# RMS norms with the root applied behind the products instead of in the turned columns

### What does this kernel compute?

```python
def rms_norm_2(x, g):
    y = x * lax.rsqrt(jnp.mean(x * x, -1, keepdims=True) + EPS)
    return y * g
def swiglu(h, wg, wu, wd):                       # wg, wu: 1024 x 2816, wd: 2816 x 1024
    return (jax.nn.silu(h @ wg) * (h @ wu)) @ wd
for l in range(2):
    x = x + 0.5 * swiglu(rms_norm_2(x, ffn1_norm[l]), ffn1_wg[l], ffn1_wu[l], ffn1_wd[l])
    z = rms_norm_2(x, mix_norm[l]) @ w_in[l]     # 1024 x 3200, split into retention, MoBA, convolution
    ...
    x = x + mix @ w_out[l]
    x = x + 0.5 * swiglu(rms_norm_2(x, ffn2_norm[l]), ffn2_wg[l], ffn2_wu[l], ffn2_wd[l])
return rms_norm_2(x, final_norm)
```

### Which lines change?

The columns are plain turned x, times the gain; each tile is turned as soon as it is written. The squares are summed beside that, and the root is multiplied in later: the row of roots is turned by two small products and multiplied into the gates; the up sums are not scaled, but half the root (in place of 0.5) multiplies the feed-forward's output; in the mixer the root is the scale of ScalarE's copies of the products. The gain is loaded one norm ahead. For a feed-forward the first low weight part is made ahead of the new columns, and in its first two steps the high products go chunk by chunk over gate and up. The last down weights are parted before the last hidden values. The columns' PSUM banks are chosen anew at each seam; the products of zeros stay at the first seam only (34 and 6 in place of 50; at the others 20 or 16 before, none now).

```diff
...
         def turn(pe):
...
             idle_products(pe, idle[0])
             setup_ready(pe)
-            if roots_ready is not None:
-                pe.wait_ge(roots_ready.sem, roots_ready.at(1))
-                for c in range(DC):
-                    for a in range(TILES):
-                        last = pe.matmul(place(c, a), src[:, a, c * P:(c + 1) * P], root_diag[:, a, :],
-                                         start=True, stop=True)
-                    if c % 2:
-                        last.then_inc(turned.sem, 1)
-                return
             for a in range(TILES):
...
-    def experts(block, layer, next_high):
+    def experts(block, layer, next_high, next_low=None):
...
             layer_norm_steps(dve, rest, stats, wanted, got)
+            if next_low is not None:
+                next_low(dve)
...
-    def rms_columns(block, gain_row, diag_at, idle, more_high=None, more_params=()):
+    def square_tile(act, a, at=SQUARES_AT):
+        tile_ready(act, a)
+        act.activation(Arena(at + a * D).take(D), x[:, a, :], ACT.Square,
+                       accum_out=square_sums[:, a:a + 1]).then_inc(squared.sem, 1)
+
+    def rms_columns(block, next_gains, banks, squares_at=SQUARES_AT, idle=(0, 0, 0), between_high=None,
+                    between_low=None, more_params=()):
...
         @block.sync
         def _(sp):
-            columns_ready(sp)
-            if not gains_loaded_ahead[0]:
-                load_gains(sp, gain_row)
-            gains_loaded_ahead[0] -= 1
             stream.issue(sp)
...
         @block.scalar
         def _(act):
-            sum_squares(act)
-            keep_high(act)
-            if more_high is not None:
-                more_high(act)
+            if between_high is None:
+                square_tile(act, 0)
+                keep_high(act)
+                square_tile(act, 1)
+            else:
+                keep_high(act)
+                between_high(act)
+                square_tile(act, 0, squares_at), square_tile(act, 1, squares_at)
 
         @block.vector
         def _(dve):
-            dve.wait_ge(rooted.sem, rooted.at(1))
-            for a in range(TILES):
-                last = dve.tensor_scalar(root_diag[:, a, :], ident[:, :], square_roots[:, a:a + 1], None, ALU.mult)
-            last.then_inc(spread_out.sem, 1)
-            keep_low(dve)
+            if between_low is None:
+                keep_low(dve)
+            else:
+                keep_low(dve, range(DC // 4))
+                between_low(dve)
+                keep_low(dve, range(DC // 4, DC // 2))
 
         @block.gpsimd
         def _(pool):
-            pool.wait_ge(squared.sem, squared.at(1))
+            pool.wait_ge(squared.sem, squared.at(TILES))
             inverse_root(pool, square_roots, square_sums, D).then_inc(rooted.sem, 1)
+            pool.wait_ge(rooted.sem, rooted.at(1))
+            pool.tensor_scalar(half_roots, square_roots, 0.5, None, ALU.mult).then_inc(rooted.sem, 1)
...
+        @block.sync
+        def _(sp):
+            if next_gains is not None:
+                columns_ready(sp)
+                load_gains(sp, next_gains)
...
+    def first_ffn_low(dve, after=0):
+        high = signal("up_high_kept")
+        dve.wait_ge(high.sem, high.at(after + 1))
+        dve.tensor_tensor(up_lo[:, 0], ffn_up_weights(stream.taken)[:, :, :, 0:P], up_hi[:, 0].bitcast(F32),
+                          ALU.subtract).then_inc(signal("up_low_kept").sem, 1)
...
+            def turn_roots():
+                pe.wait_ge(rooted.sem, rooted.at(-1))
+                for a in range(TILES):
+                    last = pe.matmul(ps[:, 0, a * P:(a + 1) * P], square_roots[:, a:a + 1].broadcast_to([P, P]),
+                                     ident[:, :], start=a == 0, stop=a == TILES - 1, skip_group_check=True)
+                last.then_inc(row_turned.sem, 1)
...
-                passes = [(h, w_part) for h in range(2) for w_part in (up_hi, up_lo)]
-                if k == 0:
-                    passes.sort(key=lambda one: one[1] is up_lo)
+                if k < 2:
+                    products = [(h, up_hi, c) for c in range(DC) for h in range(2)]
+                    products += [(h, up_lo, c) for h in range(2) for c in range(DC)]
+                else:
+                    products = [(h, w_part, c) for h in range(2) for w_part in (up_hi, up_lo) for c in range(DC)]
...
-            all_steps(pe, step, steps_total + 2, clear_sums)
+            all_steps(pe, step, steps_total + 2, clear_sums, turn_roots)
...
                 if k + 1 < steps_total:
                     high_up(k + 1, r)
+                else:
+                    high_down(k, r)
                 if k < steps_total:
-                    act.wait_ge(joined.sem, shifted(r, 2 * body, joined.at(2 * k + 1)))
+                    act.wait_ge(joined.sem, shifted(r, 3 * body, joined.at(3 * k + 3)))
...
-                dve.wait_ge(joined.sem, shifted(r, 2 * body, joined.at(2 * k + 2)))
+                dve.wait_ge(joined.sem, shifted(r, 3 * body, joined.at(3 * k + 1)))
+                dve.tensor_tensor(silu_g[:, f, :], silu_g[:, f, :], root_row, ALU.mult).then_inc(joined.sem, 1)
+                dve.wait_ge(joined.sem, shifted(r, 3 * body, joined.at(3 * k + 3)))
...
                 if k + 1 < steps_total:
                     low_up(k + 1, r)
-                if k < steps_total:
-                    hidden_parts(k, r)
-            low_up(0, 0)
-            all_steps(dve, step, steps_total + 1)
+                else:
+                    low_down(k, r)
+                if k == 0:
+                    dve.wait_ge(row_turned.sem, row_turned.at(1))
+                    dve.tensor_copy(root_row, ps[:, 0, 0:SEQ]).then_inc(row_turned.sem, 1)
+                    dve.wait_ge(row_turned.sem, row_turned.at(2))
+                hidden_parts(k, r)
+            all_steps(dve, step, steps_total)
+            if next_low is not None:
+                next_low(dve, steps_total)
+            dve.wait_ge(rooted.sem, rooted.at(0))
...
-                    last = dve.scalar_tensor_tensor(out=x[:, a, cols], in0=ps[:, 2 * h + a, :], scalar=0.5,
-                                                    in1=x[:, a, cols], op0=ALU.mult, op1=ALU.add)
+                    last = dve.scalar_tensor_tensor(out=x[:, a, cols], in0=ps[:, 2 * h + a, :],
+                                                    scalar=half_roots[:, a:a + 1], in1=x[:, a, cols], op0=ALU.mult, op1=ALU.add)
...
-        rms_columns(block, t["mix_norm_2"][layer], 0, 20, lambda act: job.part_high(act, 0, 1), more_params=[
+        rms_columns(block, t["ffn2_norm_2"][layer], (4, 5, 6, 7), IN_2, between_high=lambda act: job.part_high(act, 0, 1),
+                    between_low=lambda dve: job.part_low(dve, 0, 0), more_params=[
...
-                        act.copy(z[:, a, o_ca:o_cg], bank[:, 0:CONV_W])
-                        last = act.activation(z[:, a, o_cg:o_cg + CONV_W], bank[:, CONV_W:], ACT.Sigmoid)
+                        act.activation(z[:, a, o_ca:o_cg], bank[:, 0:CONV_W], ACT.Copy, scale=root)
+                        last = act.activation(z[:, a, o_cg:o_cg + CONV_W], bank[:, CONV_W:], ACT.Sigmoid, scale=root)
...
             for h in range(2):
+                if h == 1:
+                    first_ffn_low(dve)
...
-        experts(block, 1, first_ffn_high)
+        experts(block, 1, first_ffn_high, first_ffn_low)
         for layer in range(DEPTH):
-            ffn(block, t["ffn1_norm_2"][layer], first_mixer_high, 20 if layer else 50)
+            more = layer + 1 < DEPTH
+            if layer:
+                ffn(block, t["mix_norm_2"][layer], (6, 7, 0, 2), first_mixer_high)
+            else:
+                ffn(block, t["mix_norm_2"][layer], (0, 1, 2, 3), first_mixer_high, idle=(34, 6, 0))
             mix_out(block, second_mixer(block, layer))
-            ffn(block, t["ffn2_norm_2"][layer], first_ffn_high if layer + 1 < DEPTH else None, 16)
+            ffn(block, t["ffn1_norm_2"][layer + 1] if more else None, (2, 3, 6, 7),
+                first_ffn_high if more else None, first_ffn_low if more else None)
...
```

More of the change, by code:

```diff
@@ L442, in build_program, with column_steps @@
     x_written = signal("x_tiles_written")
-    def column_steps(src, high, low, gain=None, root_diag=None, roots_ready=None, rows_ready=None, idle=(0, 0, 0),
-                     before_turns=None, spare_bank_free=None):
+    def column_steps(src, high, low, gain=None, rows_ready=None, idle=(0, 0, 0), before_turns=None,
+                     spare_bank_free=None, banks=(0, 1, 2, 3)):
         turned, kept = signal("columns_turned"), signal("columns_high_kept")
         def place(c, a):
-            return ps[:, c // 2, (c % 2) * SEQ + a * P:(c % 2) * SEQ + (a + 1) * P]
+            return ps[:, banks[c // 2], (c % 2) * SEQ + a * P:(c % 2) * SEQ + (a + 1) * P]
         def turn(pe):
-            if rows_ready is None and roots_ready is None:
+            if rows_ready is None:
```

(123 more changed lines are left out.)

### Where does the old version spend its time?

How to read it: one execution, slowest core, us unless ns; L and a number is a source line. 1 busy time by engine, 2 the same in 40 slices (tenths; PEclk the granted TensorE clock), 3 DMA queues, 4 the chain that set the end, 5 groups by cost and what they waited for, 6 DMA issues and landing times.

```text
span 2285.2 us, 32740 instructions
## 1 busy us (share of the span) xinstructions
PE 1991.4 (87%) x13400; PEld 1390.5 (61%) x13400; DVE 1034.2 (45%) x1529; ACT 706.8 (31%) x1074; POOL 75.4 (3%) x118
## 2 busy tenths in 40 slices
PE   9999667686888986686779999999999999999998
PEld 7755224242366532242325887977887888887886
DVE  4651002010276300020105775776776776676776
ACT  5531002010145210020103333474333333564333
POOL 0100000000020000000000000000000000000000
PEclk9999889888999998888989999999999999999999
DMA  5389999999952999999998555326654564335550
GB/s 196 143 342 416 429 428 423 428 424 428 411 206 88 380 417 428 425 427 427 426 427 311 191 180 197 107 89 204 211 172 157 184 212 166 118 123 187 182 192 20
DMA packets 187951, 624.04 MB, mean 273 GB/s; under 512 B 17655, under 2 KB 129369, under 8 KB 163033
## 3 DMA queue, kind: packets, MB, share of 16 engines
q1 hardware_dynamic: 187864, 622.84, 70.3%
HBM read 621.76 MB, written 1.05 MB: 273 GB/s over the span
## 4 chain that ended last, share of the span: by engine, by line
PE 61%; DMA 26%; DVE 7%; ACT 4%; issue 1%; SPq 1%; POOL 1%; DVEq 0%; POOLq 0%; ACTq 0%
DMA weight_ring<-in_w 24%; PE psum L2885 14%; PE psum L624 10%; PE psum L2859 10%; PE psum L2888 7%; PE psum L2229 4%; PE psum L2207 3%; PE psum L2239 2%; PE psum L2286 1%; DMA weight_ring<-in_ple_gate_w 1%; PE psum L2190 1%; DVE x_both L503 1%; DVE w_lo L590 1%; DMA norm_cols<-in_ffn_norm 1%; PE psum L2381 1%
## 5 line engine op out<-in xcount | busy, mean ns | idle before, releaser
L2885 PE MATMUL psum<-x_both,up_hi 128*128 128x512 f32 x1408 | 356.5, 395 | 4.4 <-DVE x_both L503 4.2
L2207 PE MATMUL psum<-weight_ring,arena 128*32 128x256 f32 x3904 | 258.1, 416 | 113.8 <-DMA weight_ring<-in_w 113.8
L2885 PEld LDWEIGHTS psum<-x_both,up_hi 128*128 128x128 f32 x1408 | 258.3, 188 | 60.6 <-DVE x_both L503 4.5
L2207 PEld LDWEIGHTS psum<-weight_ring,arena 128*32 128x32 f32 x3904 | 125.8, 117 | 246.1 <-DMA weight_ring<-in_w 140.9
L2344 DVE TENSOR_TENSOR arena<-arena,psum 128x256 f32<-128x256 f32 x32 | 13.5, 421 | 494.9 <-PE psum L2207 494.9
L2933 DVE TENSOR_TENSOR up_lo<-weight_ring,up_hi 128x2048 fp32r<-128x2048 f32 x88 | 201.3, 2292 | 18.8 <-ACT up_hi L2907 18.4
L624 PE MATMUL psum<-w_hi,x_both 128*128 128x384 f32 (+3 forms) x896 | 206.9, 361 | 2.9 <-DVE mix_lo L752 2.1
L2229 PE MATMUL psum<-weight_ring,arena 128*32 128x512 f32 x1024 | 150.1, 717 | 62.7 <-DMA weight_ring<-in_w 51.4
L2888 PEld LDWEIGHTS psum<-x_both,up_lo 128*128 128x128 f32 x1408 | 189.9, 188 | 13.8
L2945 DVE TENSOR_REDUCE arena<-psum 128x256 f32<-128x512 f32 x176 | 113.4, 686 | 181.0 <-PE psum L2888 180.8
L2888 PE MATMUL psum<-x_both,up_lo 128*128 128x256 f32 x1408 | 193.7, 279 | 0.0
(11 more groups left out here) (369 smaller groups left out, 2453.1 us busy)
## 6 DMA issues: line engine op xcount, KB each, us to landing
weight_ring<-in_w SPq DMA_DIRECT2D x186, 2048.0 KB, 25.7
weight_ring<-in_ffn_wg SPq DMA_DIRECT2D x44, 1024.0 KB, 5.5
weight_ring<-in_ffn_wu SPq DMA_DIRECT2D x44, 1024.0 KB, 8.0
weight_ring<-in_ffn_wd SPq DMA_DIRECT2D x44, 1024.0 KB, 4.9
weight_ring<-in_w_in SPq DMA_DIRECT2D x14, 1536.0 KB, 6.9
weight_ring<-in_w_o SPq DMA_DIRECT2D x4, 2048.0 KB, 16.2
arena<-in_w SPq DMA_DIRECT2D x4, 2048.0 KB, 13.6
weight_ring<-in_ple_gate_w SPq DMA_DIRECT2D x4, 2048.0 KB, 23.5
```

Of the source, the lines that this page charges most:

```text
L2207: last = pe.matmul(ps[j * CAP:(j + 1) * CAP, 4 + k // 2, 0:QW], tokens[:, cc, :], w[c][:, j * QW:(j + 1) * QW], start=cc == 0, stop=cc == ...
L2885: last = pe.matmul(ps[:, 4 + 2 * f + h, :], w_part[:, f, h, c, :], x_both[:, :, c, :], start=c == 0, stop=False, skip_group_check=True)
```

### How fast was the old version?

| | before |
|---|---|
| median of 3 runs | 2286.79 us (2285.6 to 2289.82) |
| the profiled execution: its time / its span | 2286.96 us / 2285.2 us |
| busy share: PE, DVE, ACT, POOL | 87%, 45%, 31%, 3% |
| TensorE, 1240 to 1400 us (in a feed-forward) | 160.0 of 160.0 us busy, granted clock 1.00 |
| up high part cast on ACT (L2907) / low part subtracted on DVE (L2933), 128x2048 | mean 1901 ns / 2292 ns |
| `rms_columns`' turns (L463), 192 in 6 groups | 32 in 3.81 us |
| chain of waits, 1250 to 2286 us | PE L2885 30.6%, L2859 22.1%, L2888 15.6%, L624 12.8%; DMA of the gains 1.7%, DVE x_both L503 1.4% |

### Did it help?

Run time went down by 1.4%.

The changed kernel takes 2255.62 us (median of 4 runs, 2252.41 to 2258.72) against 2288.31 us (4 runs, 2285.6 to 2291.37): ratio 0.9857, 95% interval 0.9837 to 0.9877, or 32.7 us less. The profiled execution took 2258.72 us, the slowest of the four, so the traces show a little less than the medians do.

The account below looks back on a forecast made before the run. TensorE is never idle in the feed-forward loops, so time lies only at six seams and each feed-forward's last down product: 14, 11, 8 and four times 1 us, minus 1.5, given as 33 us off, 2254 us, range 2244 to 2268.

Parts of the forecast that it names:

- Mixer to feed-forward: Two seams after the mixers: x complete to last high product about 6.5 us in place of 13.4; 14 us in all.
- Feed-forward to mixer: Two seams ahead of the mixers: x complete to first product 8.0 us, about 2.6 left without root and diagonals; 11 in all.
- Experts to feed-forward: Seam behind the experts: loses the same detour, but a 2.29 us weight subtraction precedes VectorE's column work; 4 us off.
- Feed-forward to feed-forward: Seam between two feed-forwards: same detour lost, 2.29 us weight subtraction put ahead of VectorE's column work; 4 us off.
- The last down product of a feed-forward: End of each feed-forward: 1.08 us wait for low weights falls to 0.2, hidden chain half a microsecond longer; four times 1 us.
- The two products that turn the row of roots: Two small TensorE products per feed-forward for the root's row: a cost of 0.4 us each, minus 1.5 in the sum.
- the multiplication by the root: In the feed-forward loops: it hides in VectorE's slack; no time of its own in the sum.
- The way to slower: Without idle products TensorE falls to half speed at every seam and late roots stall first steps: about 2295 us; slower 0.04.

### Why was the prediction right, and where it was not?

The prediction said 2254 us, 33 us off; measured were 2255.62 us and 32.7 us. That the two lie 0.3 us apart is partly luck, as the changed kernel's four runs spread over 6.3 us. The main cause is the one that it named: at six places the new columns of x waited for the squares, the root and the diagonals, and now do not: the first copy into them came 4.1 to 6.9 us after x was complete, and comes 0.6 us after it at all six. With the turns made to wait for the root again, and all else as changed, the kernel took 2277.58 us, 22.0 us more.

But that cause does not stand alone. Behind the mixers the copies needed the turned x and the norm's gains, and both were late: the turns by 4.2 us, the gains by 6.9 us after x was complete. With the gain loads alone put back the changed kernel took 2273.62 us, 18.0 us more; with the gains alone loaded ahead the kernel before took 2282.89 us, 5.7 us less. 22.0 and 18.0 are more than the whole 32.7, as the two waits run side by side: removing one pays only down to the other. The prediction had this right for these seams, since it took the stretch from x complete to the last high product as one (13.4 us to about 6.5; measured 13.45 to 6.24). With the turns made to wait, 11.0 us of the gain stay; 5.7 of them are what the gains bring alone, and the rest, from shorter turns, earlier weight parts and the new order of the first products, was not taken apart.

Step by step (a stretch runs from x complete to x complete, in the one profiled execution of each kernel):

- Mixer to feed-forward, 7 us each: the feed-forwards there fell by 6.1 and 7.8 us. The first contains 0.8 us by which the next x comes later; the second contains about 0.9 us that a fall of the clock at this seam had cost the kernel before (197.4 us, where the first took 196.5). Without these both are 6.9 us.
- Feed-forward to mixer, 8.0 us from x complete to the first product cut to 2.6, so 5.4 us each: measured 7.99 to 2.48. The seam is right, but the profiled mixers fell by 2.9 and 4.2 us only. Later in the mixer TensorE waits 3.0 us for ScalarE's exponentials, and then the granted clock stayed at 0.50 for 10.2 and 6.8 us, in the kernel before for 3.4 us in both mixers. The sum had no term for this. The length is not fixed by the kernel: with the gain loads put back, and the mixers as changed, the first mixer had 3.4 us at 0.50 and took 127.9 us; in the kernel before with the gains alone loaded ahead it had 10.2 us and took 136.1. At equal lengths the change is worth 5.7 us (133.6 to 127.9) and 5.4 us (136.1 to 130.7), so the 5.4 us do reach the mixer's end. With that wait filled by products of zeros the clock stayed at 1.00 and both mixers took 127.2 us.
- Experts to feed-forward, 4 us: 2.2 in the profile. There too the clock fell, for 3.4 us (0.50 from 1231 to 1234.4). With the gain loads put back it did not, at the same seam, and the stretch was 3.7 us shorter than before. The first product comes 0.65 us later than at the other seams (3.14 us after x, 2.48): VectorE first makes the low weight part.
- Feed-forward to feed-forward, 4 us: 4.3 us by the stretch behind the seam, less the 0.8 us of the stretch ahead of it. There the weight subtraction of 2.29 us runs on VectorE ahead of the additions to x.
- The last down product of a feed-forward, 0.2 us each: its wait went from 1.08 us (for its low weights) to 0.90 us (for the hidden part, which the root's multiplication lengthens).
- The two products that turn the row of roots, 0.4 us each: the next product starts 0.36 us after they do. In the loops the multiplication by the root is hidden: steps of 8.32 us before and after.

The way to slower, half clock at every seam, did not come: in the changed kernel's trace it fell at the first seam alone, after a rest of 2.0 us, and at the others TensorE rests for only about 1.3 us between the turns and the first product. Plain turns are shorter too: 16 in 1.94 us, where 32 with the diagonals took 3.81; what that is worth alone was not measured. So the clock was priced as a rival and not in the sum, and it took some 7.5 us from the profiled execution (its six stretches sum to 1022.0 us, with the gaps filled, and the clock at 1.00 in all six, to 1014.5).

By the two traces the change saves 28.3 us and by the medians 32.7; the profiled execution was 3.1 us above its median. An estimate at equal clock, with each stretch replaced by one of its kind whose clock stayed up (a mixer by one with 3.4 us at 0.50), gives 1048.5 us before and 1015.9 changed, 32.6 us less. Whether the clock makes the difference between the traces and the medians stays open: each kernel left one trace.

### What carries over to other kernels?

A factor per row that commutes with a product need not be known before the product; put it where its result is first used, and the chain that makes it runs beside TensorE instead of in front. When several waits end at one place, look when each would end without the others before you price one: here, against the same 13 runs of the kernel before, the gains ahead alone gave 5.7 us, all the rest without them 14.9, both together 32.9. The Trainium skill, page "DMA: Bandwidth & Descriptors", section "Rules for kernel authors", advises to issue a transfer early and wait for it late; the trace agrees, with ScalarE idle for 5.59 us ahead of the copies until a small load landed, and no wait for it once it was issued one norm ahead.

### What did the runs show of the hardware?

The lower clock's stretch differs in length between executions that do nearly the same: after a rest of 3.0 us in the mixer it lasted 3.4, 6.8 or 10.2 us, and the same mixer, as changed, took 127.9 us with 3.4, 129.7 with 6.8, and 130.7 with 10.2 (twice). With the rest filled the clock did not fall, and it took 127.2 us (twice). A rest of 2.0 us at the first seam was followed by the lower clock in the changed kernel (granted clock 0.66 from 1231 to 1236) and not with the gain loads put back (1.00), though the work there is the same. The Trainium skill, page "TensorE: Matmul & The Clock Gate", section "Part 1: The HAM clock gate", says that the number of slow matmuls varies from run to run of one kernel; these traces agree, with 0.84 and 0.53 as the granted clock over 11 us of one mixer in two executions.

A late load cost more than its wait: with the gain loads put back the copies came 5.1 us later behind the first mixer and the first down product 7.0 us later, as the 16 products after the rest of 6.4 us took 5.78 us in place of 3.91 (granted clock 0.50 from 1553 to 1557).
